# A fused two-block layer on one core: norm sums in column strips, a third weight buffer, and norm factors moved behind a projection

**Profile.** One profiled execution on the slowest core, in us unless ns is written; L12 is line 12 of the kernel. 1 busy time (PEld: TensorE's weight loads), 2 busy tenths in 40 slices (PEclk: granted clock), 3 DMA queues, 4 the chain that ended last, 5 costly groups with the idle time before them and its releaser, 6 DMA issues.

```text
span 1440.9 us, 15156 instructions
## 1 busy us (share of the span) xinstructions
PE 1312.1 (91%) x5447; PEld 843.9 (59%) x5447; DVE 861.8 (60%) x2033; ACT 281.0 (20%) x680; POOL 423.6 (29%) x548
## 2 busy tenths in 40 slices
PE   7999999999999999999889999979997777777786
PEld 6887888888677777757576644436552222222222
DVE  3558466206138888734276678775767667766644
ACT  2023100130010000023333124541311112111101
POOL 0000031000100000000015445555565555655551
PEclk9999999999999999999999999999999999999999
DMA  7343565133368888567169999998999999999995
GB/s 285 119 175 118 200 147 183 61 117 117 132 234 285 298 309 290 189 248 284 66 218 424 424 422 420 417 423 358 425 425 425 425 426 424 426 426 426 425 426 247
DMA packets 119674, 428.29 MB, mean 297 GB/s; under 512 B 10818, under 2 KB 34824, under 8 KB 84400
## 3 DMA queue, kind: packets, MB, share of 16 engines
q0 software_dynamic: 37376, 272.82, 46.1%
q1 hardware_dynamic: 82224, 154.50, 29.7%
HBM read 426.08 MB, written 1.21 MB: 297 GB/s over the span
## 4 chain that ended last, share of the span: by engine, by line
PE 60%; DMA 30%; DVE 4%; ACT 3%; issue 2%; POOL 2%; SPq 0%; POOLq 0%; DVEq 0%; ACTq 0%
PE psum L570 30%; DMA wr<-peer_uv,arena 13%; DMA arena<-peer_uv,arena 12%; PE psum L1094 7%; PE psum L869 4%; DMA first_slot<-peer_uv,arena 3%; DMA xc<-peer_uv,arena 2%; PE psum L946 2%; PE psum L845 2%; PE psum L919 2%; PE psum L621 1%; PE psum L1244 1%; PE psum L1112 1%; POOL arena L2488 1%; PE psum L1065 1%
## 5 line engine op out<-in xcount | busy, mean ns | idle before, releaser
L570 PE MATMUL psum<-hT,wr 128*128 128x256 f32 x1792 | 391.4, 380 | 1.6 <-DVE hT L1666 1.6
L570 PEld LDWEIGHTS psum<-hT,wr 128*128 128x128 f32 x1792 | 339.2, 190 | 51.0 <-issue 5.3
L1094 PE MATMUL psum<-wr,arena 128*128 128x512 f32 x576 | 278.8, 614 | 40.2 <-POOL arena L2488 40.2
L2327 DVE CUSTOM_DVE_ANT_0 wr<-psum,wr 128x1024 f32<-128x1024 f32 x144 | 176.2, 1223 | 118.0 <-DMA wr<-peer_uv,arena 117.8
L1094 PEld LDWEIGHTS psum<-wr,arena 128*128 128x128 f32 x576 | 103.1, 193 | 181.0 <-issue 180.1
L2488 POOL TENSOR_SCALAR arena<-cst,arena 128x128 f32<-128x128 f32 x256 | 121.1, 473 | 193.1 <-ACT arena L1513 187.4
L2516 POOL DMA_INDIRECT wr<-peer_uv,arena x144 | 143.4, 996 | 78.5 <-PE psum L1094 52.5
L1094 PE MATMUL psum<-arena 128*128 128x512 f32 x256 | 126.0, 616 | 33.1 <-POOL arena L2488 33.1
L1513 ACT ACTIVATE arena<-arena 128x1 f32<-128x1 f32 x256 | 50.9, 202 | 502.4 <-DVE arena L2327 501.8
L2327 DVE CUSTOM_DVE_ANT_0 arena<-psum,arena 128x1024 f32<-128x1024 f32 x64 | 78.4, 1224 | 55.5 <-DMA arena<-peer_uv,arena 55.5
L1094 PEld LDWEIGHTS psum<-arena 128*128 128x128 f32 x256 | 44.2, 191 | 110.9 <-issue 110.7
(11 more groups left out here) (343 smaller groups left out, 1470.1 us busy)
## 6 DMA issues: line engine op xcount, KB each, us to landing
wr<-in_w_in SPq DMA_DIRECT2D x22, 2048.0 KB, 8.6
arena<-in_w_ada SPq DMA_DIRECT2D x12, 2048.0 KB, 9.9
wr<-in_w_up SPq DMA_DIRECT2D x22, 1024.0 KB, 8.1
arena<-piece SPq DMA_DIRECT2D x16, 1024.0 KB, 9.0
wr<-in_w_down SPq DMA_DIRECT2D x5, 2048.0 KB, 9.9
wr<-in_w_a_out SPq DMA_DIRECT2D x2, 2048.0 KB, 8.0
wr<-in_w_b_out SPq DMA_DIRECT2D x2, 2048.0 KB, 7.8
wr<-in_w_o SPq DMA_DIRECT2D x2, 2048.0 KB, 7.9
```

Of the source, the lines that this page charges most:

```text
L570: mm = nc.tensor.matmul(bank[p % 4][:, f * S:(f + 1) * S], slot(i)[:, k, n * P:(n + 1) * P], act[:, k, :], start=k == 0, stop=k == KT - 1)
L1094: mm = nc.tensor.matmul(bank[(6, 0)[t] + half][:, :], diag[:, n % DIAGS, :], gring[slot_of][:, D + half * BANK:D + (half + 1) * BANK], sta ...
L2327: V.tensor_tensor_reduce(gring[slot_of][:, 0:D], h2[t], gring[slot_of][:, 0:D], 1.0, 0.0, ALU.mult, ALU.add, dots[:, t, c:c + 1]).then_inc ...
```

**Starting point.**

| | before |
|---|---|
| median of 3 runs | 1444.95 us (1442.39 to 1446.38) |
| the profiled execution, its time | 1443.09 us |
| the profiled execution, its span | 1440.9 us |
| mean granted clock of TensorE in it | 0.986 |
| TensorE busy | 1312.1 us (91%) |
| VectorE busy | 861.8 us (60%) |
| ScalarE busy | 281.0 us (20%) |
| GpSimd busy | 423.6 us (29%) |
| moved by DMA | 428.29 MB, mean 297 GB/s |

**Task.**

```python
def gdn_branch(...):                       # first block
    q = l2norm(q) * (GDN_DK ** -0.5)       # per head of 128, over the head's features
    k = l2norm(k)
    ...
    o = gated_delta_rule_chunked(q, k, v, g, beta)
    o = o * lax.rsqrt(jnp.mean(o * o, axis=-1, keepdims=True) + EPS) * norm_g
    o = o * jax.nn.silu(z)

def second_block(...):
    ...
    mixed = jnp.concatenate([rms_norm(o_a, g_out_a[l]), rms_norm(o_b, g_out_b[l])], axis=-1)
    x = x + gate1 * (mixed @ w_out[l])
    h2 = rms_norm(x, g_ffn[l]) * (1.0 + scale2) + shift2
    x = x + gate2 * peer_ffn(h2, w_peer_q[l], keys1, keys2, peer_u[l], peer_v[l])

def peer_ffn(h, ...):                      # per token and head: 16 experts by two half-key searches
    act = gelu(einsum('cd,chkd->chk', h, u[expert]))
    out = einsum('chk,chkd->cd', g * act, v[expert])
```

**Modification.**

1. The three norm sums use 32 columns of ones: each of the four matmuls writes its own strip of 32 partitions of one bank, so that one root and one reciprocal of 128x512 cover what took four. The reciprocals then go to a DRAM tensor (4x512 numbers) and come back broadcast to 128 partitions (1 MB), from GpSimd's queue.
2. The pieces of tile 1's weights rotate through three buffers for the first ten pieces and through two for the last six. The third buffer overlaps tile 0's attention buffers, and its first load waits for the end of tile 0's attention (`pv_ready` 8).
3. Tile 0's branch outputs are transposed and projected without their norm factors. Branch b's half of the projection is accumulated in banks 6 and 7, branch a's in banks 4 and 5, and `scaled_add` applies each token's factor and the gate to each of the halves behind the projection. Branch b's half begins between the last attention steps. The sum of squares for the norm behind it is taken in two halves, and of the two operations that make each half of the routing rows one (the product with the gain) moves ahead of the norm factor.
4. In tile 1 the `ma1` transposes move from tick 77 to tick 80, and the projection takes k 4 to 7 (branch b) before k 0 to 3.
5. Three waits of TensorE move behind other work: the `turn_heads(4)` group behind one more quarter, the `bank_free` 9 waits behind 16 matmuls, and the `h0a`/`h0b` transposes behind one row of the down projection.

```diff
@@ -280,6 +280,21 @@
...
+def piece_places():
+
+    out, turns, before = [], [0, 0, 0], [None, None, None]
+    for j in range(len(PIECE_FROM)):
+        b = j % 3 if j < PIECE_WIDE else j % 2
+        out.append((b, turns[b], before[b]))
+        turns[b] += 1
+        before[b] = j
+    return out
+
+
+PIECE_WIDE = 10
+PIECE_PLACE = piece_places()
...
         sq, rn = region(70, 2048), region(78, 2048)
+        sums = [region(86, BANK), region(88, BANK), region(86, BANK)]
+        norm_kept = nc.dram_tensor("norm_kept", (3, 4, BANK), F32).ap()
         block_rows = region(78, BLK * NT * H * BLK).rearrange("p (r e c) -> p r e c", r=BLK, c=BLK)
...
-        piece = [region(50 + 8 * i, KT * 256) for i in range(2)]
+        piece = [region(kb0, KT * 256) for kb0 in (50, 58, 66)]
...
-        gated = region(66, 2 * BANK).rearrange("p (r n) -> p r n", r=2)
+        gated = region(30, 2 * BANK).rearrange("p (r n) -> p r n", r=2)
...
             for j in range(2, len(pieces)):
-                signal, count = PIECE_DONE[j - 2]
+                b, _, before = PIECE_PLACE[j]
+                signal, count = ("pv_ready", UNITS) if before is None else PIECE_DONE[before]
                 sp.wait_ge(s[signal], count)
-                sp.dma_start(piece_land(j), pieces[j]).then_inc(p_in[j % 2], 16)
+                sp.dma_start(piece_land(j), pieces[j]).then_inc(p_in[b], 16)
...
+            def column_sums():
+
+                for b in range(4):
+                    mm = nc.tensor.matmul(bank[4][32 * b:32 * b + 32, :], ones[:, 0:32], sq[:, b * BANK:(b + 1) * BANK],
+                                          start=True, stop=True)
+                return mm
+
             for n in range(2):
                 pe.wait_ge(s["sq_done"], n + 1)
-                for b in range(4):
-                    if n:
-                        pe.wait_ge(s["sqrt_done"], b + 1)
-                    nc.tensor.matmul(bank[4 + b][:, :], ones, sq[:, b * BANK:(b + 1) * BANK],
-                                     start=True, stop=True).then_inc(s["sum_ready"], 1)
+                if n == 0:
+                    pe.wait_ge(s["gt_done"], 1)
+                else:
+                    pe.wait_ge(s["sqrt_done"], 1)
+                column_sums().then_inc(s["sum_ready"], 1)
...
-            quarter(14, hT, 0)
-            quarter(14, hT, 1)
+            for n in range(3):
+                quarter(14, hT, n)
             for n in range(4, 8):
                 turn_heads(n)
-            quarter(14, hT, 2)
             quarter(14, hT, 3)
...
             for n in range(1, 4):
                 quarter(18, hT, n)
 
-            for b in range(4):
-                pe.wait_ge(bank_free[b], 9)
             pe.wait_ge(s["xz_done"], 1)
             for g in range(4):
                 pe.wait_ge(s["x_done"], 12 + g + 1)
@@ -806,6 +827,8 @@
                                           start=True, stop=True)
                 return mm
 
+            for b in range(4):
+                pe.wait_ge(bank_free[b], 9)
             for g in range(2):
...
-            for b in range(4):
-                nc.tensor.matmul(bank[4 + b][:, :], ones, sq[:, b * BANK:(b + 1) * BANK],
-                                 start=True, stop=True).then_inc(s["osum_ready"], 1)
+            column_sums().then_inc(s["osum_ready"], 1)
...
@@ -1101,11 +1123,11 @@
                 for step in range(UPS - 3, UPS):
                     if t == 0 and step != UPS - 2:
                         weights(downs_at + (step == UPS - 1))
-                    if t == 1 and step == UPS - 1:
-                        turn("h0a", 0, 0, 5)
-                        turn("h0b", 0, 4, 5)
                     pe.wait_ge(s["act_done"], step + 1)
                     for r in range(2):
+                        if t == 1 and step == UPS - 1 and r == 1:
+                            turn("h0a", 0, 0, 5)
+                            turn("h0b", 0, 4, 5)
...
+            def out_rows(n, first, ks, signal=None):
+
+                for k in ks:
+                    mm = nc.tensor.matmul(bank[first + n][:, :], hT[:, k, tiles_of[0]], slot(at["wout"] + n)[:, k, :],
+                                          start=k % 4 == 0, stop=k % 4 == 3)
+                if signal:
+                    mm.then_inc(s[signal], 1)
+
             logits(0, 7)
+            turn("mb0", 0, 4, 7)
             turned(0, 6)
             mixed(0, 5)
+            emptied(pe, "mb0")
+            weights(at["wout"])
+            out_rows(0, 6, (4, 5))
             turned(0, 7)
             mixed(0, 6)
+            out_rows(0, 6, (6, 7), "outb_ready")
             mixed(0, 7)
             turn("h1a", 1, 0, 6)
             turn("h1b", 1, 4, 6)
-            turn("mb0", 0, 4, 7)
-            emptied(pe, "mb0")
-            for n in range(2):
-                weights(at["wout"] + n)
-                for k in range(4, KT):
-                    nc.tensor.matmul(bank[6 + n][:, :], hT[:, k, tiles_of[0]], slot(at["wout"] + n)[:, k, :], start=k == 4, stop=False)
+            weights(at["wout"] + 1)
+            out_rows(1, 6, (4, 5))
             turn("ma0", 0, 0, 8)
+            out_rows(1, 6, (6, 7), "outb_ready")
             emptied(pe, "ma0")
             for n in range(2):
-                for k in range(4):
-                    mm = nc.tensor.matmul(bank[6 + n][:, :], hT[:, k, tiles_of[0]], slot(at["wout"] + n)[:, k, :], start=False, stop=k == 3)
-                mm.then_inc(s["wout_ready"], 1)
+                out_rows(n, 4, range(4), "wout_ready")
             emptied(pe, "h1a")
             emptied(pe, "h1b")
...
             until(T_TURN)
             turn("mb1", 1, 4, 11)
-            turn("ma1", 1, 0, 12)
             for q in range(4):
                 until(T_WOUT + 3 * q)
                 if q == 0:
                     emptied(pe, "mb1")
-                    emptied(pe, "ma1")
                 w = landed_piece(PIECE["wout"] + q)
-                for k in range(KT):
-                    if k == 4:
+                for k in (4, 5, 6, 7, 0, 1, 2, 3):
+                    if k == 0 and q == 0:
+                        until(T_WOUT + 2)
+                        turn("ma1", 1, 0, 12)
+                        until(T_WOUT + 3)
+                        emptied(pe, "ma1")
+                    elif k == 0:
                         until(T_WOUT + 3 * q + 1)
                     mm = nc.tensor.matmul(bank[2 + q // 2][:, (q % 2) * 256:(q % 2 + 1) * 256], hT[:, k, tiles_of[1]], w[:, k, :],
-                                          start=k == 0, stop=k == KT - 1)
+                                          start=k == 4, stop=k == 3)
...
-                for b in range(4):
-                    act.wait_ge(s["sum_ready"], 4 * n + b + 1)
-                    if n:
-                        act.wait_ge(s["qk_done"], b + 1)
-                    A_(rn[:, b * BANK:(b + 1) * BANK], bank[4 + b][:, :], ACT.Sqrt, scale=float(P) if n == 0 else 1.0,
-                       bias=eps[:, 1:2] if n == 0 else eps[:, 0:1]).then_inc(s["sqrt_done"], 1)
+                act.wait_ge(s["sum_ready"], n + 1)
+                A_(sums[n], bank[4][:, :], ACT.Sqrt, scale=float(P) if n == 0 else 1.0,
+                   bias=eps[:, 1:2] if n == 0 else eps[:, 0:1]).then_inc(s["sqrt_done"], 1)
...
-            for b in range(4):
-                act.wait_ge(s["osum_ready"], b + 1)
-                A_(rn[:, b * BANK:(b + 1) * BANK], bank[4 + b][:, :], ACT.Sqrt, scale=1.0 / P,
-                   bias=eps[:, 0:1]).then_inc(s["osqrt_done"], 1)
+            act.wait_ge(s["osum_ready"], 1)
+            A_(sums[2], bank[4][:, :], ACT.Sqrt, scale=1.0 / P, bias=eps[:, 0:1]).then_inc(s["osqrt_done"], 1)
...
 
                 c = 2 * t + 1 - br
-                act.wait_ge(s["orow_done"], c + 1)
+                if t:
+                    act.wait_ge(s["orow_done"], c - 1)
+                else:
+                    act.wait_ge(s["xn_done"], 7 + c)
...
             turn_evac("h1a", 1, mod_scale, mod_shift)
-            turn_evac("mb0", 0, lambda k: vcol("g_out_b_2", k))
             branch_stats(0, 0)
-            tile_stats(0, "x3_done")
+            for half in range(2):
+                act.wait_ge(s["x3_done"], half + 1)
+                chain(A_(rls[0].rearrange("p r u s -> p (r u s)")[:, 0:BANK], x[:, 0, half * BANK:(half + 1) * BANK], ACT.Square,
+                         accum_out=amax[:, 1 + half:2 + half]))
+                chain.wait()
+                if half == 0:
+                    chain(A_(amax[:, 3:4], amax[:, 1:2], ACT.Identity, scale=1.0 / D, bias=eps[:, 0:1]))
+                    chain.wait()
+            A_(stat[:, 4:5], amax[:, 2:3], ACT.Sqrt, scale=1.0 / D, bias=amax[:, 3:4]).then_inc(s["rt_done"], 1)
...
             for n, buf in ((0, qT), (1, kT)):
                 flat = buf.rearrange("p f s -> p (f s)")
+                dve.wait_ge(s["sqrt_done"], n + 1)
+                V.reciprocal(sums[n], sums[n]).then_inc(s["inv_done"], 1)
+                dve.wait_ge(s["norm_in"], 16 * (n + 1))
```

(96 more changed lines are left out.)

**Forecast.** TensorE's order of work bounds the kernel ahead of the first gather, the gathers at about 425 GB/s behind it. Savings of 5, 3, 2.5, 2.5 and 4 us sum to 17, about 1428 us; predicted 1427 us, between 1418 and 1438.

**Outcome.** New time over old: 0.9827, so faster.

| | before | after |
|---|---|---|
| median | 1445.41 us | 1419.6 us (1418.62 to 1422.8) |
| ratio, with its 95% interval | | 0.9827 [0.9809, 0.9844] |
| the profiled execution, its time | 1443.09 us | 1418.62 us |
| the profiled execution, its span | 1440.9 us | 1416.6 us |
| TensorE busy | 1312.1 us (91%) | 1297.8 us (92%) |

The kernel became 25.8 us faster by the medians, 24.3 us by the spans. The 3.2 MB more are the three broadcasts of the reciprocals. Of all the executions recorded of both kernels one, of the kernel before, took 1844.96 us at a granted clock of 0.695 (the others 0.981 and up), and no ratio counts it.

What follows compares the result with a forecast made beforehand.

Steps and rivals of the forecast that it cites:

- The frame: Whole kernel: TensorE's own order sets the pace ahead of the gathers; behind it the gathers do, at about 425 GB/s.
- the norm sums: Three norm sums, 3.43 us each: overlapping strips cut each to about 1 us, 7 us in all; 5 counted for shared rows.
- the moved waits: 1.5 us before the second group of transposes and 1.5 us before the second block's first ones are filled, about 3 us.
- the attention's tail: TensorE idles 3.0 of 35 us; early branch b projection fills most and the route to the norm shortens, 2.5 us.
- the gather stream: Behind the first gather: bytes moved out by the third buffer, 2.5 us, and a hole closed in tile 1's projection, 4 us.
- The way to a slower kernel: Strips don't overlap, TensorE waits about 10 us for each third-norm DRAM trip, gathers absorb other gains: about 1455 us; slower: 0.05.
- The third buffer: Tile 1's weight pieces: one 1 MB load leaves the gather stream for a stretch moving only 91 GB/s, 2.5 us.
- Tile 1's projection: TensorE's 8.8 us wait for branch a's rows is filled; DMA at 180 GB/s for 8 us loses 4.6 us; 4 counted.

**Why the prediction was right, and where its terms were off.**

The forecast was 1427 us, between 1418 and 1438; measured were 1419.6 us. The frame held: ahead of the gathers TensorE's own order sets the pace, so what it no longer does or waits for moves the first gather by as much (19.0 us), and behind it the stream at 425 GB/s carries that shift to the end and adds what is taken out of it or closed in it (5.3 us). The sum came out low, 17 us against 25.8. Term by term, against the 24.3 us of the spans: 5 counted for the norm sums and 7.3 found, 3 for the moved waits and 4.7 found, 2.5 for the attention's tail and 5.4 found, nothing for a weight block ahead of it and 1.7 found, 6.5 for the gather stream and 5.3 found.

**Main cause of the outcome.** No single part made it. The norm sums in strips made 7.3 of the 24.3 us, the new order in the tail of tile 0's attention 5.4, the gather stream 5.3 (the third weight buffer and tile 1's projection), three moved waits 4.7. The other 1.7 us are a weight block that happened to run slowly in the profile of the kernel before. Undone one at a time, the sums in strips cost 7.2 us and the order of the tail 7.9 us by the medians (8.1 and 6.6 by the ratios to the kernel before on the same chip), the moved waits 3.9 us by the ratios.

**The norm sums.** The prediction read an overlap off a neighbour: 64 instructions that alternate between opposite 64x64 quarters of the array took as long (2.01 us) as 32 in one quarter (2.00 us). It expected about 1 us for a sum in strips, and counted 5 us in place of 7 since the strips share their rows, as those quarters don't. Sharing rows costs little: the sum fell from 3.43 to 3.70 us to between 0.99 and 1.07, a factor of 3.4 against the same matmuls in one strip (3.59 us), and with all four in one strip the kernel took 7.2 us more. The Trainium skill's page "TensorEngine Tiling (Array Packing)", under "Tiling Modes", lists four tiles of 128 rows and 32 columns and says that tiles operate independently; under "Theoretical Speedup" it allows up to four times. By that rule the full 7 us were to be counted, and the trace agrees with it, with 3.4 for 4.

**The trip through DRAM.** The way to a slower kernel was that the strips don't overlap and TensorE waits for the reciprocals, twice about 10 us for the third norm, at 1455 us. (Its own terms give more: 1445 us and twice 10 are 1465.) TensorE never waited for them. VectorE's row shows the wait of the last of the three norms (start us, us, instruction, idle before it):

```profile
318.01 3.35 DVE L1955 RECIPROCAL arena<-arena 128x512 f32<-128x512 f32 x1 [8.31 <-ACT arena L1419]
328.88 0.75 DVE L1959 SCALAR_TENSOR_TENSOR arena<-arena,vec 128x512 f32<-128x512 f32 x1 [7.51 <-DMA arena<-norm_kept]
```

Out and back take 7.5 us, less than the three reciprocals of 3.35 us that are saved on VectorE, and TensorE is busy with weight blocks meanwhile (52.0 us without a wait behind the third sum).

**The moved waits** were taken as the two listed idle times, 3 us. They gave 4.7 us in the traces (2.0, 1.0 and 1.7): the prediction left out the bank waits' 1.0 us, and the other two stretches gained 0.5 and 0.2 us more than the idle time listed for them. There the transposes right behind the wait were quicker themselves, 1.91 in place of 2.45 us and 0.87 in place of 1.09. Put back, the three made the first gathered set 5.0 us later.

**The attention's tail was the step that missed most: 2.5 us counted, 7.1 found** from the start of tile 0's last weight block to tile 1's token matmuls. The prediction took TensorE's 3.0 us of idle time in 35 as all that the order could win. It left out TensorE's busy time, which a clock below 1.00 lengthens, though the row that it quoted had a granted clock of 0.95. These are stretches of the kernel before, with the granted clock in the third column from the right, 0.50 being the lower of its two levels, 1.2 in place of 2.4 GHz:

```profile
686.50:690.00 3.50, 3.50 (x7) 1.44 (x6) 0.00 (x0) 0.67 (x2) 0.00 (x0) 0.51 0.00 0
...
704.30:706.40 2.10, 1.93 (x10) 1.53 (x9) 0.68 (x3) 2.09 (x5) 0.00 (x0) 0.50 0.00 0
```

The first of them lies in the weight block, which took 8.58 us in the kernel before and 6.88 in the changed one. These 1.7 us can't be put down to the change: of tile 0's last two weight blocks one has such a slow piece in nearly every profile, both have it in the only profile of the kernel before, and neither in one of the kernel with branch b's half of the projection begun late. Two profiles of kernels with the new order had it in the last block too (8.25 and 8.30 us), and the tail behind it was the same 23.4 us as without it.

The 5.4 us of the tail itself are 2.9 us of idle time (3.03 before, 0.12 after) and 2.5 us of busy time: the same 105 instructions took 25.83 us before and 23.30 after. A full clock alone would not have won those 2.5 us. While TensorE is slow, the chain of waits of the kernel before runs over ScalarE and VectorE, which make branch b's norm factor (704.06 is a load of ScalarE's table), and only the four transposes at its end stand on it, 0.94 us where the next four take 0.45 at full clock:

```profile
703.05 0.38 ACT arena L1478
...
704.06 1.28 ACT L1487
...
706.42 0.94 PE psum L910 x4
```

By that chain the clock cost about 0.5 us before, an estimate from these two durations, and the rest of the 5.4 us is the new order's: it takes the norm factors out of that chain and gives TensorE long matmuls meanwhile.

The fall follows a stretch of short transposes and 64-column matmuls with waits of 0.7 us and less between them. With branch b's matmuls of 512 columns laid between those steps, the clock stayed at 1.00 through the tail behind the last block in all six profiles with the new order, 23.4 us long in each. With the late half that same tail took 29.6 us in the profile in which the clock fell and 25.5 in the one in which it didn't. With the whole tail in the old order it fell in both profiles, and the kernel took 7.9 us more in one comparison and 8.6 in another (6.6 and 7.4 by the ratios). That is more than the 5.4 us, because there the fall lasted into the projection: 16 instructions of 512 columns took 9.22 us in place of 7.13, and in the kernel before they took 7.13.

The Trainium skill's page "TensorE: Matmul & The Clock Gate", in Part 1, calls the slow level the default that activity lifts, and warns that the number of slow matmuls at a kernel's start differs from run to run. The traces show such a difference inside a kernel: one program, the changed kernel with branch b's half begun late, took 7.62 us for 12 instructions in one profile and 5.42 us in another.

Whether the early half or the factors behind the projection did more is not sharply settled: with the early half alone undone the median lay 4.8 us above the changed kernel, and the whole old tail 3.9 us above that, with overlapping intervals.

**The third buffer** was to move 1 MB out of the gather stream, 2.5 us. With two buffers the kernel took 1.4 us more (2.0 by the spans), with the first gathered set at the same time. Direction and place are as forecast; the size is within what the runs scatter.

**Tile 1's projection** was counted at 4 us. TensorE's wait of 8.8 us for branch a's rows is gone, and the hole in the DMA rate shrank from 6.3 to 2.2 us where the two orders are compared on one kernel; in time it is 3.1 us (2.8 by the spans). With the third buffer's 2.0 us by the spans that is 4.8 of the stream's 5.3 us. What is left of the hole stands behind a wait that the new order uncovered: TensorE goes on to branch b's transposed rows sooner, and waits 4.8 us for ScalarE. In the changed kernel ScalarE first takes the sum of squares and the root for branch a's factor and then a gelu of the stream, with two table loads of 1.28 us among them, before it writes those rows (start us, us, instruction, idle before it):

```profile
943.01 0.63 ACT L1515 ACTIVATE arena<-xc 128x512 f32<-128x512 f32 x1 [0.64 <-DVE xc L2185]
...
946.76 1.13 ACT L1439 ACTIVATE hT<-psum,vec 128x128 f32<-128x128 f32 x4
```

**What to carry to other kernels.**

Where one engine sets the pace up to a point and a saturated stream from there on, lay the two chains side by side by the start of the same work: each stretch's gain can be read off. Here the five parts undone one at a time added up to 22.7 of 25.0 us by the ratios, closer than intervals of 2.5 us for each would lead one to expect. Idle time is not all that a chopped stretch costs TensorE: look at the granted clock of the stretches of a few us in it. With long matmuls laid between the short ones TensorE gained 2.9 us of idle time here and, at a clock of 1.00, 2.5 us of busy time. And then ask what stands on the chain of waits there: slow matmuls beside a chain of ScalarE and VectorE steps cost little as long as that chain stands. And a reduction over partitions by a block of ones needed no more than 32 columns of ones here; four matmuls wrote four strips at once, in under a third of the time, if something later can take the sums in that form.

**What the runs showed of the hardware.**

- Four float32 matmuls of 512 columns with 128 rows and 32 stationary columns each took 1.07 us when they wrote four different strips of 32 partitions, and 3.59 us when all wrote the same strip, each in a bank of its own. Full-width ones took 3.70 us in the same place.
- The granted clock of TensorE fell to 0.50 without any long wait: with the tail in the old order the longest idle time in the 8 us ahead of the fall was 0.66 us, among transposes and matmuls of 64 and 128 columns. It stayed there for about 8 us (0.50 from 692.7 to 701.0 us), the last 4.0 us of which were matmuls of 512 columns. With matmuls of 512 columns laid between the short ones it stayed at 1.00 through the tail in all six profiles.
- Whether it falls at such a place differs between executions of one program: with branch b's half of the projection begun late the tail took 36.5 us in one profile and 32.4 us in another. That is a part of the scatter of that kernel's runs, 1418.86 to 1427.34 us.
- An 8 KB write to DRAM and the broadcast of it back to 128 partitions (1 MB) took 1.9 us and 4.9 us from issue to landing, 7.5 us of waiting in all for the third norm.
